# One more query piece kept in the place of the constants

**Profile.** The page is one execution under the profiler, slowest core; times in us unless marked ns, Lnnn a source line. Parts: engine busy times, 40 slices in busy tenths (PEclk is TensorE's granted clock), DMA queues, the critical chain, the costliest instruction groups (busy, mean ns, idle before and its releaser), DMA issues.

```text
span 3526.5 us, 31042 instructions
## 1 busy us (share of the span) xinstructions
PE 2832.5 (80%) x10259; PEld 1622.2 (46%) x10259; DVE 2217.1 (63%) x3120; ACT 759.3 (22%) x1195; POOL 1210.6 (34%) x1028
## 2 busy tenths in 40 slices
PE   7999857878787788777789998578788878877776
PEld 7888733423342343232388787234234323432322
DVE  6776576566655666555567756766566566655655
ACT  4454411111111111111144553111111111110111
POOL 0000064444444444443300000644444544544432
PEclk9999979999999999999999999799999999999999
DMA  5445499999999999999944464999999999999998
GB/s 183 153 146 196 171 381 420 419 421 421 421 420 422 420 417 413 421 417 419 408 136 156 144 215 165 405 420 419 421 419 419 420 422 420 418 417 422 421 422 340
DMA packets 239655, 1243.85 MB, mean 353 GB/s; under 512 B 24680, under 2 KB 33072, under 8 KB 107440
## 3 DMA queue, kind: packets, MB, share of 16 engines
q0 software_dynamic: 147456, 1073.81, 73.6%
q1 hardware_dynamic: 92080, 168.51, 14.0%
HBM read 1240.14 MB, written 2.10 MB: 352 GB/s over the span
## 4 chain that ended last, share of the span: by engine, by line
DMA 47%; PE 39%; DVE 7%; issue 5%; POOL 1%; DVEq 1%; ACT 1%; SPq 0%; POOLq 0%; ACTq 0%
DMA work<-in_peer_v_dram,idx_v 45%; PE PS L511 18%; PE PS L851 17%; DMA work<-in_peer_u_dram,idx_u 2%; DVE work L1929 1%; DVE xs L1955 1%; DVE lo L1386 1%; POOL work L1251 1%; PE PS L567 1%; PE PS L609 0%; PE PS L632 0%; PE PS L621 0%; PE PS L787 0%; DVE lo L1736 0%; SPq L450 0%
## 5 line engine op out<-in xcount | busy, mean ns | idle before, releaser
L851 PE MATMUL PS<-work,diag 128*128 128x512 f32 x3968 | 1854.0, 614 | 621.9 <-DMA work<-in_peer_v_dram,idx_v 460.7
L1929 DVE CUSTOM_DVE_ANT_0 work<-work,hn 128x2048 f32<-128x2048 f32 x512 | 1170.1, 2291 | 822.1 <-DMA work<-in_peer_u_dram,idx_u 816.5
L851 PEld LDWEIGHTS PS<-work,diag 128*128 128x128 f32 x3968 | 737.5, 194 | 1708.5 <-issue 1307.0
L1251 POOL DMA_INDIRECT work<-in_peer_u_dram,idx_u x512 | 645.4, 1261 | 1141.8 <-DVEq L1885 865.4
L1251 POOL DMA_INDIRECT work<-in_peer_v_dram,idx_v x512 | 565.0, 1103 | 1142.6 <-PE PS L851 1001.2
L1183 ACT ACTIVATE diag<-cst,act_k 128x128 f32<-128x128 f32 x496 | 185.3, 397 | 1210.7 <-PE PS L851 1200.8
L511 PE MATMUL PS<-hT_hi,hi 128*128 128x256 f32 x960 | 286.0, 298 | 27.1 <-DVE lo L1736 15.9
L511 PE MATMUL PS<-hi,hT_hi 128*128 128x512 f32 (+1 forms) x704 | 275.2, 391 | 4.7 <-DVE lo L1386 4.7
L511 PE MATMUL PS<-hT_lo,hi 128*128 128x256 f32 x960 | 274.4, 286 | 0.0
L511 PE MATMUL PS<-hT_hi,lo 128*128 128x256 f32 x960 | 274.2, 286 | 0.0
L511 PE MATMUL PS<-lo,hT_hi 128*128 128x512 f32 (+1 forms) x704 | 269.1, 382 | 0.0
(11 more groups left out here) (283 smaller groups left out, 1673.0 us busy)
## 6 DMA issues: line engine op xcount, KB each, us to landing
raw<-in_w_in_dram SPq DMA_DIRECT2D x40, 1024.0 KB, 5.0
gain<-in_w_in_dram SPq DMA_DIRECT2D x38, 1024.0 KB, 5.0
raw<-in_peer_query_dram SPq DMA_DIRECT2D x24, 1024.0 KB, 16.0
raw<-in_w_out_dram SPq DMA_DIRECT2D x16, 1024.0 KB, 5.0
gain<-in_w_out_dram SPq DMA_DIRECT2D x16, 1024.0 KB, 5.1
work<-in_peer_query_dram SPq DMA_DIRECT2D x8, 1024.0 KB, 7.8
work<-in_peer_u_dram,idx_u POOLq DMA_INDIRECT x512, 16.4
work<-in_peer_v_dram,idx_v POOLq DMA_INDIRECT x512, 15.3
```

The source lines that it names most:

```text
L851: mm = pe.matmul(PS[:, j, :], diag[:, n % RING, :], vrow[n % RING][:, j * 512:(j + 1) * 512], start=(k == 0), stop=(k == (TOPK - 2 if last ...
L1251: pool.indirect_dma_start(out=dst, out_offset=None, in_=tables[table], in_offset=bass.IndirectOffsetOnAxis(ap=idx, axis=0)).then_inc(loade ...
L1929: dve.tensor_tensor_reduce(r, r, hn[:, b, :], 1.0, 0.0, ALU.mult, ALU.add, pre[:, b, k:k + 1]).then_inc(u_free.sem, 1)
```

**Old kernel.**

- median of 3 runs: 3533.47 us
- lowest and highest: 3525.97 and 3533.71 us
- profiled execution, its time: 3528.28 us
- its span (first to last instruction): 3526.5 us
- mean granted TensorE clock: 0.968
- PE, DVE, POOL, ACT busy: 80%, 63%, 34%, 22%
- moved by DMA: 1243.85 MB, mean 353 GB/s

**Computes.**

```python
def peer_ffn(x, w_query, sub_keys, expert_u, expert_v):
    q = (xt @ w_query).reshape(t, PEER_HEADS, 2, PEER_KEY_DIM // 2)
    s1 = jnp.einsum('thd,hnd->thn', q[:, :, 0], sub_keys[0])
    s2 = jnp.einsum('thd,hnd->thn', q[:, :, 1], sub_keys[1])
    ...                                    # top 16 of each, then the 16 best pairs of each head and token
    pre = jnp.einsum('td,thkd->thk', xb, expert_u[ib])
    act = jax.nn.gelu(pre, approximate=False) * gb
    return jnp.einsum('thk,thkd->td', act, expert_v[ib])

for l in range(DEPTH):                     # DEPTH = 2
    h = rms_norm(x, norm_mix[l])
    x = x + hybrid_mixer(h, w_in[l], w_out[l], ...)
    h = rms_norm(x, norm_ffn[l])
    x = x + peer_ffn(h, peer_query[l], peer_sub_keys[l], peer_u[l], peer_v[l])
```

**Change tried.** The constants that the retrieval needs (`ident` and now also `iota`, 144 columns, `KEPT`) stand first in `cst`; the tile grows to 144 + 2048 columns. Behind the kept part lands query piece j = 5 (`QP + 1`), loaded during the output projection of each layer, ahead of `load_piece(48)`. The retrieval then loads 11 pieces through `raw0` instead of 12. Since the piece overwrites the other constants, these 1920 columns (0.983 MB) are loaded again for layer 1. The 4 KB tile `lb_rows` moves into an unused part of `keysT`, and the loop on ACT is written out, as its pieces now come from two places.

```diff
-for _name, _n in (("ident", P), ("causal", P), ("levels", NL * P), ("window", 2 * P), ("cos", NB * 32),
-                  ("sin", NB * 32), ("pick", NH * P), ("iota", TOPK)):
+for _name, _n in (("ident", P), ("iota", TOPK), ("causal", P), ("levels", NL * P), ("window", 2 * P), ("cos", NB * 32),
+                  ("sin", NB * 32), ("pick", NH * P)):
...
+KEPT = P + TOPK
...
-        cst = sb("cst", [P, NCONST])
+        cst = sb("cst", [P, KEPT + QC * 512])
...
-        lb_rows = sb("lb_rows", [DEPTH * NH, P])
+        lb_rows = keysT[0:DEPTH * NH, 2 * HEADS - 1, :]
...
+        query_raw = {QP + 1: cst[:, KEPT:KEPT + QC * 512]}
+
+        def query_landing(j):
+
+            return query_raw.get(j, raw0[:])
...
-        wq_loaded = signal("wq_loaded", (QPIECES - QP) * 16)
+        wq_loaded = signal("wq_loaded", (QPIECES - QP - 1) * 16)
+        early_loaded = signal("early_loaded", 16)
...
                 stop_until(sp, "sp", wq_lo_ready.sem, wq_lo_ready.upto(l, 0))
                 load_piece(0)
-                if l == 0:
-                    sp.dma_start(cst[:, P:], consts[:, P:]).then_inc(consts_loaded.sem, 16)
+                sp.dma_start(cst[:, KEPT:NCONST], consts[:, KEPT:]).then_inc(consts_loaded.sem, 16)
...
+                sp.dma_start(query_landing(QP + 1).rearrange("p (c n) -> p c n", c=QC), query_columns(1, 1)).then_inc(early_loaded.sem, 16)
                 for p in range(IN_PIECES + 4, PIECES):
                     load_piece(p)
...
                 load_query(QP)
-
-                for j in range(QP + 1, QPIECES):
-                    stop_until(sp, "sp", wq_lo_ready.sem, wq_lo_ready.upto(l, j))
+                for j in range(QP + 2, QPIECES):
+                    stop_until(sp, "sp", wq_lo_ready.sem, wq_lo_ready.upto(l, QP + 1 if j == QP + 2 else j))
                     load_query(j)
...
-                if l == 0:
-                    pe.wait_ge(consts_loaded.sem, 16)
+                pe.wait_ge(consts_loaded.sem, consts_loaded.upto(l, 16))
...
-                    act.wait_ge(wq_loaded.sem, wq_loaded.upto(l, 16 * (QP * i + q + 1)))
-
-                    act.wait_ge(query_done.sem, query_done.upto(l, QP * i + QP + q - 1))
-                    act.activation(hi[q % 2][:].bitcast(F32R), raw0[:], ACT.Copy).then_inc(wq_hi_ready.sem, 1)
+                    j = QP * i + QP + q
+                    if j in query_raw:
+                        act.wait_ge(early_loaded.sem, early_loaded.upto(l, 16))
+                    else:
+                        act.wait_ge(wq_loaded.sem, wq_loaded.upto(l, 16 * (1 if j == QP else j - QP)))
+
+                    act.wait_ge(query_done.sem, query_done.upto(l, j - 1))
+                    act.activation(hi[q % 2][:].bitcast(F32R), query_landing(j), ACT.Copy).then_inc(wq_hi_ready.sem, 1)
...
-                with act.Fori(0, HEADS // 2 - 1) as i:
+                for i in range(HEADS // 2 - 1):
                     for r in range(2):
                         act_head(2 * i + r, r, i)
```

More of the change, by code:

```diff
@@ L283, in trunk @@
         const_loaded = signal("const_loaded", 0)
-        consts_loaded = signal("consts_loaded", 0)
+        consts_loaded = signal("consts_loaded", 16)
         x_loaded = [signal(f"x_loaded{b}", 0) for b in range(NB)]
@@ L403, in _ @@
         def _(sp):
-            sp.dma_start(lb_rows[:], hgrn_lb_logits.rearrange("l (h p) -> (l h) p", p=P)).then_inc(const_loaded.sem, 16)
-            sp.dma_start(cst[:, 0:P], consts[:, 0:P]).then_inc(const_loaded.sem, 16)
+            sp.dma_start(lb_rows, hgrn_lb_logits.rearrange("l (h p) -> (l h) p", p=P)).then_inc(const_loaded.sem, 16)
+            sp.dma_start(cst[:, 0:KEPT], consts[:, 0:KEPT]).then_inc(const_loaded.sem, 16)
             for b in range(NB):
@@ L487, in _ @@
             pe.wait_ge(const_loaded.sem, 32)
-            pe.transpose(PS[:, 7, 0:DEPTH * NH], lb_rows[:], ident[0:DEPTH * NH, 0:DEPTH * NH]).then_inc(setup_turned.sem, 1)
+            pe.transpose(PS[:, 7, 0:DEPTH * NH], lb_rows, ident[0:DEPTH * NH, 0:DEPTH * NH]).then_inc(setup_turned.sem, 1)
             def transposed(f, src, g, b):
@@ L1410, in _ @@
                 split_to(3)
-                if l == 0:
-                    dve.wait_ge(consts_loaded.sem, 16)
+                dve.wait_ge(consts_loaded.sem, consts_loaded.upto(l, 16))
                 dve.wait_ge(small_loaded.sem, small_loaded.upto(l, 4 * 16))
@@ L1741, in split_query @@
                     dve.wait_ge(wq_hi_ready.sem, wq_hi_ready.upto(l, QP * i + QP + q + 1))
-                    dve.tensor_tensor(lo[q % 2][:].bitcast(F32R), raw0[:], hi[q % 2][:], ALU.subtract).then_inc(wq_lo_ready.sem, 1)
+                    dve.tensor_tensor(lo[q % 2][:].bitcast(F32R), query_landing(QP * i + QP + q), hi[q % 2][:], ALU.subtract).then_inc(wq_lo_ready.sem, 1)
                 def take_out(o):
```

**Predicted.** Retrievals were taken as bound by DMA bytes, the output projection by PE. Loads removed -5.0, constants reloaded +2.4, piece 48 delayed +5.4 give +2.8 us: 3533.5 + 2.8, about 3536 us, range 3525 to 3545 us.

**Effect.** Change in run time: +0.19%.

| | before | changed |
|---|---|---|
| median of 20 runs | 3529.51 us | 3536.50 us |
| lowest to highest | 3525.97 to 3536.62 us | 3530.65 to 3541.08 us |
| profiled execution (its span) | 3528.28 us (3526.5) | 3535.51 us (3533.7) |

The ratio is 1.0019, 95% interval [1.0014, 1.0025]: slower by 4.9 to 8.8 us, inside the bound of 0.3%. With twenty runs the median of before is 3529.51 us, where three had given 3533.47. The forecast was +2.8 us; measured are +7.0 us, and +7.2 us between the two profiled spans.

The account below looks back on a forecast made before the run.

Parts of the forecast that it names:

- narrower forecast of +1 to +5 us: Whole kernel: likeliest outcome, around the sum of +2.8 us; chance 58%.
- smaller form of rival B: Output projections: one more pair of pieces late in each layer, +8 us, within 0.3%; chance 3%.
- rival B: Output projections: delay paid more than once as later pairs are late too, sum +19 us, about 3552 us; chance 8%.
- rival C: Retrieval: ACT's loop jumps cost code fetches, so writing it out gains 3 us, or 64 us at most; chance 6%.
- rival A: Output projections: the added megabyte is hidden, total -2.6 us, about 3531 us; chance 20%.
- the third term: Output projections: the load ahead of piece 48 delays it by +2.70 and +2.67 us, together +5.4 us.
- the delay goes through once: Output projections: piece 49 stays covered and the queue drains between pairs, so the 2.7 us is paid once per projection.
- 0.15 of room: Layer 0 projection: lo part of piece 48 done at 346.13 us, 0.15 us before PE starts it.
- the signs I had listed: Changed profile: PE idles some 2.7 us before piece 48 in each layer, nowhere else in the projection; retrievals 2.5 us shorter.
- D: Whole kernel: piece 48 lands on time and the constants cost nothing, -5 us, about 3528.5 us; chance 5%.
- the 0.84: Whole kernel: chance given to a result within 0.3% (10.6 us) of no change; 0.09 slower, 0.07 faster.

Follow-up runs that it names:

- e2: Kernel before with only the loop on ACT written out: 3528.14 against 3528.91 us, ratio 0.9999 [0.9990, 1.0008].
- e8: The changed kernel unaltered, run and profiled again: 3536.61 against 3529.84 us for the kernel before, ratio 1.0022.
- e4: Changed kernel with 11 unused matmuls put on PE ahead of its wait for piece 48: 3531.74 against 3528.91 us for before, ratio 1.0010.
- e1: Changed kernel with query piece 5 loaded behind the last output projection piece, not ahead of piece 48: 3526.05 against 3528.91 us for before, ratio 0.9992.
- e3: Changed kernel with query piece 5 back in the `raw0` chain, constants still reloaded: 3530.76 against 3528.91 us for before, ratio 1.0006.
- e5: Changed kernel with piece 5 behind the last projection piece and constants reloaded behind piece 1 of layer 1: 3521.99 against 3529.84 us for before, 0.9982.
- e6: Changed kernel with half of query piece 5 ahead of piece 48, half behind the last piece: 3531.93 against 3529.84 us for before, ratio 1.0010.
- e7: Changed kernel with the `ffn_gain` load moved from ahead of piece 48 to behind piece 49: 3526.82 against 3529.84 us for before, ratio 0.9995.
- e9: Same kernel as e5, run again: 3524.07 against 3528.07 us for the kernel before, ratio 0.9986.
- e10: Same kernel as e1, run again: 3524.77 against 3528.07 us for the kernel before, ratio 0.9989.

**Why the prediction was right or wrong.**

**Right.** The direction, the range for the time (3525 to 3545 us), and that it stays within 0.3%. Not right is the narrower forecast of +1 to +5 us, which had 58%: measured are +7.0 us. The outcome nearest to that in size was the smaller form of rival B, +8 us at 3%, and that came about in another way. The retrieval is bound by bytes: a load less gave 2.2 and 2.3 us, forecast 2.50 each. Over all profiles, those with 12 loads have 1244.2 to 1245.1 us in retrieval 0 and those with 11 have 1240.6 to 1243.3. The reload cost 2.1 us, forecast 2.4. The loop on ACT brought nothing that could be seen: e2's interval reaches down to -3.5 us, which excludes the 64 us of rival C and does not quite exclude its 3 us, but the retrievals of e2's profile are not shorter than those of before. That the load ahead of piece 48 is not hidden (against rival A) held in both layers.

**The step that failed** is the third term, "+5.4 us" for the projections, with the sentence that the delay goes through once. It measured 10.2 us in the first profile and 4.1 + 4.3 = 8.4 in e8. Two sizes in it were off.

First, the wait. I gave it 2.85 and 2.67 us of bytes, less 0.15 of room in layer 0. That room was misread: it runs from the end of the `lo` part to the start of PE, and the earlier trace rows show 0.14 us of issue between these two where there is no room at all. Layer 0 had a pause of 2.40 us, and ACT starts piece 48 2.40 us later against the issue of piece 44 (40.78 us in place of 38.38): 1.92 by the landing, less than the bytes at 368 GB/s, and 0.48 by the added issue on SP. I had named the 0.50 us of the issue and then left it out; the errors partly cancelled. Layer 1 had 3.60 more than before: the load's landing took 9.65 us in place of 6.72 (+2.93), and its issue came 0.68 us later behind piece 44's, from the added issue and a slower set of key issues (8.53 us in place of 8.33). How much of this is the scatter of layer 1 stays open; in e8 it was 2.64 more.

Second, the clock, which had no term at all. A pause of PE was priced at its length. Behind it the granted clock fell to 0.50 and the next 48 matmuls cost 1.6 and 2.6 us more, 67% and 72% of the added wait again. e4 shows that this part goes when PE is kept busy through the same wait.

**Rival B** had the right kind of answer, paid more than once, for the wrong reason. It looked for later pieces that would be late as well. None were: behind piece 49 the chain of the changed kernel is PE alone, and pieces 50 to 56 take 38.10 us for 168 matmuls in both kernels and both layers. Of the signs I had listed, the pause at piece 48 and nowhere else came; its length was off in layer 1, and I had not listed the clock.

**The chances.** The outcomes that I put within 0.3% (the forecast, A, D and the smaller B) already add up to 0.86, and most of C comes on top, so the 0.84 was too low; the outcome lies within.

**What I said of the runs.** The median of before was 5.2 us over its profiled execution with three runs and is 1.2 us over it with twenty; adding 2.8 us to the median of three gave 3536 us, which met the measured 3536.5 us in part because that median was 4 us too high.

**What to carry to other kernels.**

A load moved out of a stage that is bound by bytes is worth its bytes, 2.2 to 2.3 us per megabyte here, if it lands in a real gap of another stage. Look for the gap ahead of the point on the queue, not in the stage's mean: the DMA share of the projection was far under 1, and still the one place chosen had none, while 60 us later the same load was free. And price a new pause of TensorE at its length and, if it is as long as those here, at a likely second charge: behind each of the five pauses of 2.40 us or more at piece 48 the matmuls were slow, though a pause of this length is not always followed by that (below).

**What the runs showed of the hardware.**

The pauses of PE ahead of piece 48 and what the same 48 matmuls took behind them, from all profiles but e4, whose wait is filled: ten pauses of 0.16 to 1.66 us (before, e1, e2, e3, e5, e6, e7, e9, e10) with 11.14 to 11.17 us behind them; then 2.40 us and 12.78; 2.62, 12.64 (e8); 2.65, 12.76 (e6); 2.80, 12.78 (e8); 3.76, 13.74. In the ones that took 11.14 to 11.17 us the matmuls ran at full speed; behind the five others the granted clock had a stretch at 0.50. I had not expected that two and a half microseconds of pause, amid a stage in which PE is otherwise busy, could do this.

The length of the pause alone does not decide it. In the mixer of layer 0 all twelve profiles have a pause of 2.53 to 2.55 us at the same place of the program. The clock stays at 1.00 through it and behind it in the profile of before and the first one of the changed kernel, and falls in the ten others. The changed kernel shows both, above in its first profile, below in its second (e8); each time a row of PE's timeline, a window and a row of the chain:

```profile
165.62 0.38 PE L518 MATMUL PS<-hT_hi,hi 128*128 128x256 f32 x1 [2.54 <-DVE lo L1396]
164.00:168.00 4.00, 2.38 (x20) 2.38 (x21) 3.93 (x5) 0.00 (x0) 0.00 (x0) 1.00 0.29 70
165.62 6.01 PE PS L518 x48
...
165.39 0.58 PE L518 MATMUL PS<-hT_hi,hi 128*128 128x256 f32 x1 [2.54 <-DVE lo L1396]
164.00:168.00 4.00, 2.61 (x12) 2.62 (x13) 3.85 (x6) 0.00 (x0) 0.00 (x0) 0.64 0.34 89
165.39 7.40 PE PS L518 x48
```

The same kernel, the same pause, and 6.01 or 7.40 us for the 48 matmuls behind it. What decides between the two was not tried.

This is a likely source of part of the spread of the runs: e5 and e1 have the same code up to 1640 us, and of the windows of 50 us in layer 0's mixer e5 has a clock of 0.97 from 50 to 100 and from 250 to 300 us where e1 has 1.00, and 0.93 from 150 to 200 us where e1 has 0.97; it issues piece 44 2.95 us later. That the spread as a whole comes from this was not tried.
